# The end of an odd layer: the last recurrent item ahead of the spatial mixes, gates taken tile by tile from PSUM, output weights in eight chunks

## The chip, the cores and the metric

The kernel runs on one core of a Trainium2 chip. Its time is device time in microseconds (us). The core's engines are TensorE (PE in the profile; its weight loads are PEld), VectorE (DVE), ScalarE (ACT), GpSimd (POOL) and SyncE (SP), which issues most of the transfers. Each works through its own instructions in order and waits on semaphores for the others.

## The reference

A backbone of two layers over 1024 latent tokens and 256 context tokens of width 1024. The odd layer has two parts side by side, a bidirectional gated recurrence and a spatial gate, whose outputs go through one matrix:

```python
    for d, reverse in enumerate((False, True)):
        h_c, h_c_last = linear_scan(*lru_coeffs(xc_c, d), zero, reverse)
        h_l, _ = linear_scan(*lru_coeffs(xc, d), h_c_last, reverse)
    y_rec = (h_lat_dirs[0] + h_lat_dirs[1]).astype(gb.dtype) * jax.nn.gelu(gb)

    def spatial_gate(u, v):
        n = length // SG_CHUNK
        vb = layernorm(jax.nn.gelu(v), sg_norm_g).reshape(b, n, SG_CHUNK, SG_GROUPS, SG_GROUP_DIM)
        mixed = jnp.einsum('gij,bnjgc->bnigc', sg_w, vb) + sg_b.T[:, :, None]
        return jax.nn.gelu(u) * mixed.reshape(b, length, SG_WIDTH)

    y_lat = jnp.concatenate([y_rec, spatial_gate(u, v)], axis=-1) @ w_out
```

`lru_coeffs` makes two gates by block-diagonal products and sigmoids, and from them a decay and an input. After the mixer comes an expert-choice mixture: softmax over 16 experts, each expert takes its best 128 tokens, and their gated MLP outputs are added to the stream.

## The kernel before

Everything is f32. A product of two f32 matrices that is not small is done in three f32r products: each operand is split into a rounded part (a CAST on ScalarE) and the remainder (a subtraction on VectorE). The order on every engine is written out by hand.

In the odd layer the list `odd_order` (line 254 on) sets one order for TensorE, ScalarE and VectorE. It has eight recurrent items; item `it` has the channels `c = it // 2` and the direction `it % 2`. Each has two gate products (`ga` and `gx`, line 1966, plain f32, 1280 columns in three pieces), then, on ScalarE, two sigmoids (line 2049), a tanh and an exp, and a square root (line 2058); on VectorE, a product with the convolution (line 2137), three instructions (lines 2140 to 2143), a product with the root, and two scans. Behind each item stands a filling of other products: the jobs `gb` and `u` (lines 544 to 546, 48 products, emptied by ScalarE's GELU, line 2040), tiles of `v` (lines 581 to 583), and the mixes. Jobs use PSUM banks 0 to 2 and 3 to 5 in turn, so that a job waits until the job two before it has been emptied.

The mixes come behind `u2`: for each of 8 token tiles four products of 128 columns in plain f32 (line 1984) into bank 6 or 7. VectorE adds the bias (line 2105) and writes the sum to SBUF, and only then may the mix two further on use the bank. VectorE comes to that behind the scans of item 6. Then it multiplies the GELU of u by the sums, one column block of 1024 at a time (`dve_gate_applied`, line 2172). Item 7 and `u3` follow.

The output projection (`pe_wout`) takes a token tile in 48 products (lines 767 to 769: eight row blocks k, two halves, three products) into banks 4 and 5 or 6 and 7. It begins when the recurrent part, all gates, the rounded weights (line 1208 on ScalarE, four pieces of two row blocks), their remainders (line 1194 on VectorE) and tile 0's own split (lines 1232 and 1238) are done. The weights' place in SBUF is that of the job weights, so SyncE requests them (lines 1361 and 1363) when all jobs are done. Behind each tile VectorE multiplies by the modulation and adds the residual (lines 1258, 1260), then come a norm, transposes (line 520), the router's logits (line 785) and the softmax. After the last tile VectorE ranks the tokens and TensorE transposes the result (line 794 and 798); the experts follow. SyncE requests the first expert weights (line 1457) between the tiles' loads and stores.

## Time and profile before

| | |
|---|---|
| median of three runs | 2653.34 us (2649.62 to 2656.38) |
| profiled execution, its own time | 2649.22 us |
| span from the first to the last instruction | 2647.4 us |
| mean granted TensorE clock | 0.941 |
| TensorE busy | 2354.5 us, 89% |
| VectorE busy | 1793.8 us, 68% |
| ScalarE busy | 1417.3 us, 54% |
| share of the chain that ended last | TensorE 84%, VectorE 7%, transfers 4%, ScalarE 4% |

The span is that of the one profiled execution; all row times are counted from its start. The chain follows back, from the last instruction, what released each step. A matmul record's length overlaps with the next one's; the distance between two starts is the rate. A plain f32 product leaves two records. The granted clock is a share of 2.4 GHz: 1.00 is 2.4 GHz and 0.50 is 1.2 GHz. The odd layer's end and the projection lie between 1800 and 1990 us.

### The profile page before, as it was taken

How to read it: one execution, taken by the hardware profiler on the slowest of the kernel's cores; microseconds unless marked ns; L12 is line 12 of the kernel's file. 1: busy time of each engine (PE TensorE's matmuls, PEld its weight loads, DVE VectorE, ACT ScalarE, POOL GpSimd, SP SyncE). 2: the span in 40 equal slices, each digit the busy share in tenths (PEclk: the TensorE clock that was granted, in tenths of full speed). 3: DMA queues.
4: the chain of work that ended last, by engine and by line, in shares of the span. 5: the costliest groups of instructions: out<-in, count | busy, mean ns of one | idle time of the engine just before them, and what ended most of it. 6: DMA issues, size and time to landing. Idle time of an engine off the chain costs nothing.

```text
span 2647.4 us, 33888 instructions
## 1 busy us (share of the span) xinstructions
PE 2354.5 (89%) x13012; PEld 1791.6 (68%) x13012; DVE 1793.8 (68%) x1983; ACT 1417.3 (54%) x1435; POOL 191.8 (7%) x222
## 2 busy tenths in 40 slices
PE   5999998789739999999999969998791999999994
PEld 3787777568626666666666647776571788888883
DVE  5623222465577888878888756566557899999995
ACT  6400112565515666666656543666351777777773
POOL 0000000000010101101101010000000011111110
PEclk9899999899859999999999979999895999999997
DMA  6024545545306877877878751010543899999995
GB/s 241 24 84 133 164 149 132 224 168 210 141 28 262 283 289 289 296 295 285 306 274 284 295 166 29 28 44 20 200 152 135 322 394 390 388 388 388 387 379 182
DMA packets 194244, 585.53 MB, mean 221 GB/s; under 512 B 19560, under 2 KB 64352, under 8 KB 187616
## 3 DMA queue, kind: packets, MB, share of 16 engines
q1 hardware_dynamic: 178592, 529.61, 53.8%
q0 software_dynamic: 12336, 48.24, 6.7%
q10 hardware_dynamic: 3216, 6.29, 0.6%
q8 instruction: 70, 1.15, 0.2%
q14 instruction: 30, 0.25, 0.0%
HBM read 536.88 MB, written 47.21 MB: 221 GB/s over the span
## 4 chain that ended last, share of the span: by engine, by line
PE 84%; DVE 7%; DMA 4%; ACT 4%; issue 1%; SPq 0%; POOL 0%; ACTq 0%; POOLq 0%; DVEq 0%
PE ps L1506 14%; PE ps L1508 14%; PE ps L1507 14%; PE ps L1519 6%; PE ps L544 5%; PE ps L545 4%; PE ps L546 4%; PE ps L767 3%; PE ps L769 2%; PE ps L768 2%; PE ps L486 1%; PE ps L520 1%; PE ps L1527 1%; PE ps L581 1%; PE ps L582 1%
## 5 line engine op out<-in xcount | busy, mean ns | idle before, releaser
L1715 DVE TENSOR_TENSOR R_H_r<-R_M,R_W_r 128x2048 fp32r<-128x2048 f32 x336 | 761.3, 2288 | 148.0 <-ACT R_W_r L1620 147.9
L1620 ACT CAST R_W_r<-R_M 128x2048 fp32r<-128x2048 f32 x336 | 640.5, 1914 | 220.9 <-PE ps L1508 86.7
L1508 PE MATMUL ps<-R_W_r,R_C_r 128*128 128x512 f32 x1536 | 609.3, 397 | 0.0
L1506 PE MATMUL ps<-R_W_r,bc_r 128*128 128x512 f32 x1024 | 415.0, 405 | 13.2 <-DVE R_C_r L1733 9.5
L1507 PE MATMUL ps<-R_H_r,bc_r 128*128 128x512 f32 x1024 | 405.6, 396 | 0.0
L1508 PEld LDWEIGHTS ps<-R_W_r,R_C_r 128*128 128x128 f32 x1536 | 291.1, 190 | 66.9
L544 PE MATMUL ps<-R_H_r,R_W_r 128*128 128x512 f32 (+1 forms) x632 | 233.3, 369 | 16.6 <-DVE R_W_r L885 8.9
L1506 PEld LDWEIGHTS ps<-R_W_r,bc_r 128*128 128x128 f32 x1024 | 194.2, 190 | 70.9 <-issue 17.4
L545 PE MATMUL ps<-R_C_r,R_W_r 128*128 128x512 f32 (+1 forms) x632 | 229.3, 363 | 0.0
L546 PE MATMUL ps<-R_H_r,R_W_r 128*128 128x512 f32 (+1 forms) x632 | 228.8, 362 | 0.0
L1507 PEld LDWEIGHTS ps<-R_H_r,bc_r 128*128 128x128 f32 x1024 | 194.5, 190 | 43.2
L1506 PE MATMUL ps<-R_W_r,R_M_r 128*128 128x512 f32 x512 | 202.5, 396 | 7.0 <-DVE R_C L1805 4.5
L1507 PE MATMUL ps<-R_H_r,R_M_r 128*128 128x512 f32 x512 | 202.5, 396 | 0.0
L885 DVE TENSOR_TENSOR R_W_r<-R_W,R_W_r 128x1024 fp32r<-128x1024 f32 x41 | 49.6, 1221 | 166.6 <-ACT R_W_r L881 166.2
L544 PEld LDWEIGHTS ps<-R_H_r,R_W_r 128*128 128x128 f32 x632 | 119.7, 189 | 57.1 <-issue 30.7
L1519 PE MATMUL ps<-R_M,R_C 128*32 128x512 f32 x1344 | 154.1, 596 | 0.0
L881 ACT CAST R_W_r<-R_W 128x1024 fp32r<-128x1024 f32 x41 | 42.7, 1047 | 192.1 <-DMA R_W<-in_ev_w_in 181.3
L767 PE MATMUL ps<-R_H_r,R_M_r 128*128 128x512 f32 x288 | 117.6, 408 | 20.9 <-DVE R_C_r L1238 18.7
L546 PEld LDWEIGHTS ps<-R_H_r,R_W_r 128*128 128x128 f32 x632 | 119.7, 189 | 18.7
L545 PEld LDWEIGHTS ps<-R_C_r,R_W_r 128*128 128x128 f32 x632 | 119.9, 190 | 17.1
L1506 PEld LDWEIGHTS ps<-R_W_r,R_M_r 128*128 128x128 f32 x512 | 97.7, 191 | 40.8 <-issue 19.8
L1627 ACT ACTIVATE R_C<-ps,modc,scg 128x128 f32<-128x128 f32 x128 | 48.2, 458 | 143.7 <-PE ps L1527 72.4
(290 smaller groups left out, 3696.3 us busy)
## 6 DMA issues: line engine op xcount, KB each, us to landing
R_M<-in_moe_w_gate SPq DMA_DIRECT2D x114, 1024.0 KB, 8.2
R_M<-in_moe_w_down SPq DMA_DIRECT2D x112, 1024.0 KB, 7.7
R_M<-in_moe_w_up SPq DMA_DIRECT2D x110, 1024.0 KB, 7.4
bc<-in_ada_w SPq DMA_DIRECT2D x28, 1024.0 KB, 4.9
R_H<-in_moe_w_up SPq DMA_DIRECT2D x18, 1024.0 KB, 9.5
R_H<-in_moe_w_down SPq DMA_DIRECT2D x16, 1024.0 KB, 10.4
R_H<-in_moe_w_gate SPq DMA_DIRECT2D x14, 1024.0 KB, 10.0
R_W<-in_ev_w_in SPq DMA_DIRECT2D x25, 512.0 KB, 4.0
```

Source lines behind the costliest of these rows:

```text
L544: pe.matmul(o, wh[:, k, :], tokens_of(R_Hr, k, c0, cn), start=(k == 0), stop=False)
L545: pe.matmul(o, wh[:, k, :], tokens_of(R_Cr, k, c0, cn), start=False, stop=False)
L546: ins = pe.matmul(o, wl[:, k, :], tokens_of(R_Hr, k, c0, cn), start=False, stop=(k == KC - 1))
L767: pe.matmul(o, xh, whi_out[:, k, cs], start=(k == 0), stop=False)
L768: pe.matmul(o, xh, wlo_out[:, k, cs], start=False, stop=False)
L769: ins = pe.matmul(o, xl, whi_out[:, k, cs], start=False, stop=(k == KC - 1))
L1506: pe.matmul(o, hi[:, k, :], wh[:, kk, cs], start=(k == 0), stop=False)
L1507: pe.matmul(o, hi[:, k, :], wl[:, kk, cs], start=False, stop=False)
L1508: ins = pe.matmul(o, lo[:, k, 0:P], wh[:, kk, cs], start=False, stop=(k == KC - 1))
L1519: ins = pe.matmul(ps[32 * q:32 * q + C, cbank, :], full[:, 2 * j + kk, P:P + C], w[:, kk, c * BANK:(c + 1) * BANK], start=(j == 0), stop=( ...
L1620: nc.scalar.copy(whi[j], raw[slot + j]).then_inc(unit_high_done, 1)
L1715: nc.vector.tensor_tensor(wlo[j], raw[slot + j], whi[j], ALU.subtract).then_inc(unit_low_done, 1)
```

## The change

It changes only the odd layer's end and the projection behind it:

- the mixes stand behind item 7 and `u3`: six at the end of the list, two more between the projection's tiles 0 and 1, in other banks;
- the bias is a fifth product in each mix (a row of ones by the bias row, which is now a single row in SBUF);
- VectorE no longer adds the bias; it multiplies u by the mix straight from PSUM, one token tile at a time in two instructions of 256 elements, and tile i of the projection waits for its own gates alone;
- the output weights come as eight row blocks of 512 KB, each into a place that comes free at another time (of the convolution's output or the job weights); each is rounded and subtracted by itself, blocks 0 to 2 within items 6 and 7;
- the rounded tiles lie elsewhere, and the first three units of expert weights are requested after the projection instead of during it.

```diff
+        w1_at = [(R_M, R_Mr, 0), (R_W, R_Wr, 0), (R_W, R_Wr, 1024), (R_M, R_Mr, 2048), (R_M, R_Mr, 3072),
+                 (R_M, R_Mr, 4096), (R_W, R_Wr, 2048), (R_W, R_Wr, 5120)]
+        w1_raw = [plain[:, a:a + D] for plain, _, a in w1_at]
+        w1_lo = [rounded[:, a:a + D] for _, rounded, a in w1_at]
+        w1_hi = [R_Mr[:, 1024:2048], R_Wr[:, 3072:4096], R_Wr[:, 4096:5120]] + [R_Hr[:, D * i:D * (i + 1)] for i in range(5)]
+
+        def out_weights(l, k):
+
+            return (whi_out[:, k, :], wlo_out[:, k, :]) if l == 0 else (w1_hi[k], w1_lo[k])
...
-                [("u", 2)] + [("mix", t) for t in range(TL)], [("u", 3)]]
+                [("u", 2)], [("u", 3)] + [("mix", t) for t in range(TL - 2)]]
+        mix_bank = (6, 7, 3, 0, 1, 2, 3, 0)
...
-            if l == 1:
-                pe.wait_ge(recurrent_part_done, 1)
-                pe.wait_ge(spatial_gate_applied, TL + 4)
...
                     pe.wait_ge(mixed_high_done, r0 + i + 1)
                     pe.wait_ge(mixed_low_done, r0 + i + 1)
+                    if l == 1 and i == 1:
+                        pe.wait_ge(spatial_gate_applied, 2)
                     for k in range(KC):
                         if i >= 3 and k == 2:
                             logits_folded(i - 3)
-                        if i == 0 and k % 2 == 0:
-                            pe.wait_ge(wout_high_done, 4 * l + k // 2 + 1)
-                            pe.wait_ge(wout_low_done, 4 * l + k // 2 + 1)
+                        if i == 0 and (l == 1 or k % 2 == 0):
+                            pe.wait_ge(wout_high_done, 4 + k + 1 if l == 1 else k // 2 + 1)
+                            pe.wait_ge(wout_low_done, 4 + k + 1 if l == 1 else k // 2 + 1)
+                        wh, wl = out_weights(l, k)
...
                     ins.then_inc(projected, 1)
+                    if l == 1 and i == 0:
+                        for t in (TL - 2, TL - 1):
+                            pe.wait_ge(spatial_gate_applied, t - 3)
+                            mix_tile(pe, t)
                 if 1 <= i <= nt:
                     if l == 0 and i == 1:
                         pe.wait_ge(recip_roots_done, 10)
+                    if l == 1 and i == 1:
+                        pe.wait_ge(spatial_gate_applied, TL)
...
+        def act_w1_high(act, k):
+
+            act.wait_ge(*odd_wout_loaded[k])
+            if k == 3:
+                act.wait_ge(job_done, len(jobs))
+                act.wait_ge(v_tile_done, 2 * NT + 2 * TL)
+            nc.scalar.copy(w1_hi[k], w1_raw[k]).then_inc(wout_high_done, 1)
+
+        def dve_w1_low(dve, k):
+            dve.wait_ge(wout_high_done, 4 + k + 1)
+            nc.vector.tensor_tensor(w1_lo[k], w1_raw[k], w1_hi[k], ALU.subtract).then_inc(wout_low_done, 1)
...
                 else:
                     act.wait_ge(recurrent_part_done, 1)
-                    act.wait_ge(spatial_gate_applied, TL + 4)
+            if l == 1:
+                act.wait_ge(spatial_gate_applied, i + 1)
...
-            for c in range(1 if l == 0 else 0, 4):
-                if l == 1 and c == 2:
-                    dve_tile_low(dve, l, 0)
-                dve_wout_low(dve, l, c)
-            own.do(nc.vector.memset(affT[0:ne, :], -1.0))
+            if l == 0:
+                for c in range(1, 4):
+                    dve_wout_low(dve, c)
+                own.do(nc.vector.memset(affT[0:ne, :], -1.0))
+            else:
+                dve_gate_applied(dve, 0)
+                dve_w1_low(dve, 3)
+                dve_tile_low(dve, l, 0)
+                for k in range(4, KC):
+                    dve_w1_low(dve, k)
+                for t in range(1, 4):
+                    dve_gate_applied(dve, t)
             dve.wait_ge(gate_rows_loaded, 64 if l == 0 else 96)
             for i in range(nt + 3):
                 if i + 1 < nt:
                     dve_tile_low(dve, l, i + 1)
+                if l == 1 and i == 0:
+                    dve_gate_applied(dve, 4)
+                    dve_gate_applied(dve, 5)
                 if i < nt:
                     n = n0 + i
                     dve.wait_ge(projected, r0 + i + 1)
@@ -1258,6 +1303,10 @@
                     own.do(nc.vector.tensor_tensor(y, y, bc[:, row * D:(row + 1) * D], ALU.mult))
                     dve.wait_ge(tile_loaded[n % 2], 16 * xl_count[n])
                     nc.vector.tensor_tensor(XB[n % 2], XB[n % 2], y, ALU.add).then_inc(residual_added, 1)
+                if l == 1 and i == 0:
+                    dve_gate_applied(dve, 6)
+                    dve_gate_applied(dve, 7)
+                    own.do(nc.vector.memset(affT[0:ne, :], -1.0))
...
-            if l == 1:
-                act_weights_high(act, l, 0)
-            act_weights_high(act, l, 1)
-            if l == 1:
+            if l == 0:
+                for c in range(1, 4):
+                    act_weights_high(act, c)
+            else:
+                for k in range(3, KC):
+                    act_w1_high(act, k)
                 act_tile_high(act, l, 0)
-            act_weights_high(act, l, 2)
-            act_weights_high(act, l, 3)
...
             else:
+                def load_rows(k):
+                    sp.dma_start(w1_raw[k], w[:, k, :]).then_inc(odd_wout_loaded[k][0], 16)
+
+                sp.wait_ge(lru_item_done, 4)
+                load_rows(0)
+                sp.wait_ge(job_done, job_at[("u", 1, True)] + 1)
+                load_rows(1)
+                sp.wait_ge(lru_item_done, 6)
+                load_rows(3)
+                sp.wait_ge(job_done, job_at[("u", 2, True)] + 1)
+                load_rows(2)
+                sp.wait_ge(last_conv_read, 1)
+                load_rows(4)
+                load_rows(5)
                 sp.wait_ge(job_done, len(jobs))
-                sp.wait_ge(v_tile_done, 2 * NT + 2 * TL)
-                sp.dma_start(wout[:, 0:6, :], w[:, 0:6, :]).then_inc(wout_loaded[0], 16)
-                sp.wait_ge(lru_item_done, 8)
-                sp.dma_start(wout[:, 6:8, :], w[:, 6:8, :]).then_inc(wout_loaded[1], 16)
+                load_rows(6)
+                load_rows(7)
                 sp.wait_ge(recurrent_part_done, 1)
                 load_gate_rows(sp, 1)
             sl, sc_ = (x_rows, c_rows) if l == 0 else (xres, xres)
-            if l == 1:
-                sp.wait_ge(spatial_gate_applied, TL + 4)
...
-                if l == 1 and 1 <= i <= 2:
-                    load_first_unit(sp, l, i - 1)
                 if l == 1 and i == 7:
                     sp.wait_ge(mixed_low_done, NT + TL)
-                    for u in (2, 3, 4):
+                    for u in (3, 4):
                         load_first_unit(sp, l, u)
                 if l == 1 and i == nt:
+                    sp.wait_ge(projected, NT + TL)
+                    for u in (0, 1, 2):
+                        load_first_unit(sp, l, u)
                     sp.wait_ge(logits_done, NT + TL)
                     load_first_unit(sp, l, 5)
                 if i == 0:
...
+        def mix_tile(pe, t):
+
+            pe.matmul(ps[:, mix_bank[t], :], ones[0:1, :], sgb_row, start=True, stop=False)
+            for g in range(4):
+                ins = pe.matmul(ps[:, mix_bank[t], g * P:(g + 1) * P], vln[:, t, g * P:(g + 1) * P], sgwT[:, g, :],
+                                start=False, stop=(g == 3))
+            ins.then_inc(spatial_mixed, 1)
+
         def pe_odd(pe):
             n0 = norm0["mix1"]
             for t in range(NT):
@@ -1977,13 +2045,14 @@
                         pe.wait_ge(v_gelu_done, b - 1)
                     v_tile(pe, b, t, 1)
                 elif kind == "mix":
-                    pe.wait_ge(v_normed, TL)
-                    if b >= 2:
-                        pe.wait_ge(spatial_gate_applied, b - 1)
-                    for g in range(4):
-                        ins = pe.matmul(ps[:, 6 + b % 2, g * P:(g + 1) * P], vln[:, b, g * P:(g + 1) * P], sgwT[:, g, :],
-                                        start=True, stop=True)
-                    ins.then_inc(spatial_mixed, 1)
+                    if b == 0:
+                        pe.wait_ge(v_normed, TL)
+                        pe.wait_ge(odd_weights_loaded, 80)
+                    if b == 2:
+                        pe.wait_ge(job_emptied_by_scalar, emptied["act"][len(jobs) - 1])
+                    if b == 3:
+                        pe.wait_ge(job_emptied_by_scalar, emptied["act"][len(jobs)])
+                    mix_tile(pe, b)
...
+                        if b == 6:
+                            act_w1_high(act, 0)
+                            act_w1_high(act, 1)
+                        if b == 7:
+                            act_w1_high(act, 2)
                         act.wait_ge(lru_square_done, b + 1)
...
                 if kind == "mix":
-                    dve.wait_ge(spatial_mixed, b + 1)
-                    dve.wait_ge(odd_weights_loaded, 80)
-                    own.mark(nc.vector.tensor_tensor(vln[:, b, :].rearrange("p (g n) -> p g n", g=4),
-                                                     ps[:, 6 + b % 2, :].rearrange("p (g n) -> p g n", g=4), sgb, ALU.add))
-                    dve.wait_ge(vector_own, own.n)
-                    dve.sem_inc(spatial_gate_applied, 1)
-                    if b == TL - 1:
-                        for g in range(3):
-                            dve_gate_applied(dve, g)
                     continue
-                if (kind, b) == ("u", 3):
-                    dve_gate_applied(dve, 3)
...
                     nc.vector.tensor_scalar(TMP[2], TMP[2], 2e-35, None, ALU.max).then_inc(lru_square_done, 1)
+                    if b == 6:
+                        dve_w1_low(dve, 0)
+                    if b == 7:
+                        dve_w1_low(dve, 2)
                     dve.wait_ge(lru_root_done, b + 1)
...
-        def dve_gate_applied(dve, g):
-
-            dve.wait_ge(job_emptied_by_scalar, emptied["act"][job_at[("u", g, True)] + 1])
-            u3 = uS[g].rearrange("p (t n) -> p t n", t=TL)
-            nc.vector.tensor_tensor(u3, u3, vln[:, :, g * P:(g + 1) * P], ALU.mult).then_inc(spatial_gate_applied, 1)
+        def dve_gate_applied(dve, t):
+
+            dve.wait_ge(spatial_mixed, t + 1)
+            if t == 0:
+                dve.wait_ge(job_emptied_by_scalar, emptied["act"][len(jobs)])
+            mixed = ps[:, mix_bank[t], :].rearrange("p (h g n) -> p h g n", h=2, g=2)
+            for h, region in enumerate((R_H, R_C)):
+                u = region[:, KC * LAT:KC * T].rearrange("p (g t) -> p g t", g=2)[:, :, t * P:(t + 1) * P]
+                ins = nc.vector.tensor_tensor(u, u, mixed[:, h], ALU.mult)
+            ins.then_inc(spatial_gate_applied, 1)
```

How the rows of the engines' programs stand before and after; line numbers of the rows after are those of the changed file, where the gate products have line 2034, the jobs 564 to 566, the mixes 2007 and 2009 and the projection 787 to 789.

TensorE before, from the end of `u2` to the start of `u3`:

```order
L545 MATMUL ps<-R_C_r,R_W_r 128x512
L546 MATMUL ps<-R_H_r,R_W_r 128x512
L1984 MATMUL ps<-R_M 128x128 x32
L1966 MATMUL ps<-R_M 128x512 x2
L1966 MATMUL ps<-R_M 128x256
L1966 MATMUL ps<-R_M 128x512 x2
L1966 MATMUL ps<-R_M 128x256
L544 MATMUL ps<-R_H_r,R_W_r 128x512
```

TensorE after, at the same place:

```order
L565 MATMUL ps<-R_C_r,R_W_r 128x512
L566 MATMUL ps<-R_H_r,R_W_r 128x512
L2034 MATMUL ps<-R_M 128x512 x2
L2034 MATMUL ps<-R_M 128x256
L2034 MATMUL ps<-R_M 128x512 x2
L2034 MATMUL ps<-R_M 128x256
L564 MATMUL ps<-R_H_r,R_W_r 128x512
```

The 32 products of the mixes have left this place. TensorE after, from the end of `u3` to the start of the projection (in between stand four more pairs like the one shown):

```order
L566 MATMUL ps<-R_H_r,R_W_r 128x512
L2007 MATMUL ps<-R_M,ones 128x512
L2009 MATMUL ps<-R_M 128x128 x4
L2007 MATMUL ps<-R_M,ones 128x512
L2009 MATMUL ps<-R_M 128x128 x4
```

Here stood the projection's first product right behind `u3`; now six mixes stand between them, with a bias product in each.

VectorE before, from the end of item 7 (the product with gb) to tile 1's subtraction:

```order
L2162 TENSOR_TENSOR R_M<-R_M,bc 128x1024 [waits job_emptied_by_scalar,lru_item_done]
L2172 TENSOR_TENSOR R_C<-R_C,R_M 128x1024 [waits job_emptied_by_scalar]
L1194 TENSOR_TENSOR R_W_r<-R_W,R_H_r 128x2048 [waits wout_high_done] x2
L1238 TENSOR_TENSOR R_C_r<-R_M,R_M_r 128x4x128 [waits mixed_high_done]
L1238 TENSOR_TENSOR R_C_r<-R_H,R_M_r 128x2x128
L1238 TENSOR_TENSOR R_C_r<-R_C,R_M_r 128x2x128
L1194 TENSOR_TENSOR R_W_r<-R_W,R_H_r 128x2048 [waits wout_high_done] x2
L1248 MEMSET R_M 48x512
```

VectorE after, at the same place (2233 is the product with gb, 2247 the gate, 1242 a weight block's subtraction, 1273 a tile's):

```order
L2233 TENSOR_TENSOR R_M<-R_M,bc 128x1024 [waits job_emptied_by_scalar,lru_item_done]
L2247 TENSOR_TENSOR R_H<-R_H,ps 128x2x128 [waits job_emptied_by_scalar,spatial_mixed]
L2247 TENSOR_TENSOR R_C<-R_C,ps 128x2x128
L1242 TENSOR_TENSOR R_M_r<-R_M,R_H_r 128x1024 [waits wout_high_done]
L1273 TENSOR_TENSOR R_C_r<-R_M,R_H_r 128x4x128 [waits mixed_high_done]
L1273 TENSOR_TENSOR R_C_r<-R_H,R_H_r 128x2x128
L1273 TENSOR_TENSOR R_C_r<-R_C,R_H_r 128x2x128
L1242 TENSOR_TENSOR R_M_r<-R_M,R_H_r 128x1024 [waits wout_high_done] x2
L1242 TENSOR_TENSOR R_W_r<-R_W,R_H_r 128x1024 [waits wout_high_done] x2
L2247 TENSOR_TENSOR R_H<-R_H,ps 128x2x128 [waits spatial_mixed]
L2247 TENSOR_TENSOR R_C<-R_C,ps 128x2x128
```

Five weight blocks of eight are left behind item 7, tile 0's split stands ahead of four of them, and the gates of single tiles take the place of whole column blocks.

ScalarE after, in item 6 between the exp (2125) and the next gate product's sigmoid; before, nothing stood between the exp and the root's table load:

```order
L2125 ACTIVATE R_W<-R_W,lruc 128x1280
L1238 CAST R_M_r<-R_M 128x1024 [waits wout_loaded0]
L1238 CAST R_W_r<-R_W 128x1024 [waits unit_loaded0]
L2132 ACT_TABLE_LOAD
L2132 ACTIVATE R_W<-R_W 128x1280 [waits lru_square_done]
L2109 ACT_TABLE_LOAD
L2109 ACTIVATE R_C<-ps 128x1024 [waits job_done]
```

## Rows read from the trace of the kernel before

**Rows 1.** Chain of waits, 1800 to 1900 us: start, length, what.

```profile
1807.09 5.59 DMA R_W<-in_od_w_in
...
1829.69 4.54 PE ps L1984 x24
...
1837.46 4.30 PE ps L1966 x12
...
1852.69 10.62 DMA R_W<-in_od_w_out
...
1869.76 1.28 DVE R_C_r L1238 x3
```

**Rows 2.** TensorE in order of time: start, length, instruction, idle before it.

```profile
95.64 4.65 PE L608 MATMUL ps<-bc 32*128 32x512 f32 x10
...
1763.17 0.47 PE L544 MATMUL ps<-R_H_r,R_W_r 128*128 128x512 f32 x1 [3.68 <-DVE R_W_r L885]
...
1824.66 1.95 PE L1984 MATMUL ps<-R_M 128*128 128x128 f32 x16
1829.69 0.55 PE L1984 MATMUL ps<-R_M 128*128 128x128 f32 x1 [3.08 <-DVEq L2108]
...
1841.41 0.58 PE L544 MATMUL ps<-R_H_r,R_W_r 128*128 128x512 f32 x1
...
1871.40 0.77 PE L767 MATMUL ps<-R_H_r,R_M_r 128*128 128x512 f32 x1 [18.73 <-DVE R_C_r L1238]
...
1877.49 0.39 PE L769 MATMUL ps<-R_H_r,R_C_r 128*128 128x512 f32 x1
...
1896.11 1.03 PE L520 MATMUL ps<-ident,R_W 128*128 128x128 f32 x8
```

**Rows 3.** ScalarE in order of time, 1811 to 1868 us.

```profile
1811.22 1.03 ACT L881 CAST R_W_r<-R_W 128x1024 fp32r<-128x1024 f32 x1
...
1823.00 1.27 ACT L2058 ACTIVATE R_W<-R_W 128x1280 f32<-128x1280 f32 x1 [2.65 <-DVE R_W L2143]
...
1825.58 1.02 ACT L2040 ACTIVATE R_C<-ps 128x1024 f32<-128x1024 f32 x1
1828.98 1.28 ACT L2049 ACT_TABLE_LOAD   x1 [2.38 <-DVE R_M L2150]
...
1841.80 1.33 ACT L2049 ACTIVATE R_W<-ps,vcol 128x1280 f32<-128x1280 f32 x1 [0.82 <-PE ps L1966]
...
1866.94 0.61 ACT L1232 CAST R_M_r<-R_M 128x512 fp32r<-128x512 f32 x1
...
1867.77 0.40 ACT L1232 CAST R_M_r<-R_C 128x256 fp32r<-128x256 f32 x1
```

**Rows 4.** VectorE in order of time, 1824 to 1886 us.

```profile
1824.30 1.49 DVE L2145 TENSOR_TENSOR R_W<-R_W 128x1280 f32<-128x1280 f32 x1 [1.34 <-ACT R_W L2058]
...
1828.82 0.67 DVE L2105 TENSOR_TENSOR R_M<-ps,R_M 128x512 f32<-128x512 f32 x1
...
1858.34 1.23 DVE L2162 TENSOR_TENSOR R_M<-R_M,bc 128x1024 f32<-128x1024 f32 x1
...
1870.28 0.42 DVE L1238 TENSOR_TENSOR R_C_r<-R_H,R_M_r 128x256 fp32r<-128x256 f32 x1
...
1885.43 1.23 DVE L1258 TENSOR_TENSOR ps<-ps,bc 128x1024 f32<-128x1024 f32 x1 [8.06 <-PE ps L769]
```

**Rows 5.** Windows: stretch, length, busy per engine, granted clock, DMA share, GB/s.

```profile
1830.00:1835.00 5.00, 4.96 (x30) 4.80 (x30) 2.48 (x4) 0.27 (x1) 0.00 (x0) 0.69 0.00 0
...
1860.00:1865.00 5.00, 0.00 (x0) 0.00 (x0) 0.70 (x1) 1.66 (x1) 0.00 (x0) 0.50 1.02 416
```

**Rows 6.** Transfers: job weights of the odd layer (eight, 512 KB), second output-weight load.

```profile
DMA to landing us min/median/max: 3.9/4.1/5.6
R_W<-in_od_w_out SPq DMA_DIRECT2D x1, 1024.0 KB, 7.5
```

**Rows 7.** TensorE in order of time: the transposes behind the ranking.

```profile
2023.96 0.34 PE L798 MATMUL ps<-ident,tkg 48*128 48x48 f32 x1 [35.95 <-DVE tkg L1291]
```

49 lines of the change are left out of this document (28 added, 21 removed).

## The prediction

> **What bounds the kernel now.** I read the page's slices first (TensorE at nine tenths or more almost everywhere, with holes between the stages), then the chain of waits over the end of the odd layer, then each engine's order of time there. The reader is to see three holes in front of the output projection. First, TensorE does two spatial mixes in 1.95 us and then stands for 3.08 us, because the third mix needs a PSUM bank that VectorE frees only after the scans of recurrent item 6 [rows 2]; VectorE's first bias addition starts at 1828.82 [rows 4]. Second, the six other mixes run from 1829.69, and the gate products of item 7 start only at 1837.46, in line behind them [rows 1]. ScalarE, which takes those products through the sigmoids, had had its table ready since 1830.26 and takes the second of them at 1841.80 [rows 3]. Third, after the last product job (u3, from 1841.41 to 1852.69), TensorE stands for 18.7 us: 3 MB of output weights take 10.62 us to land, ScalarE and VectorE split the first chunks and the first tile, and the projection starts at 1871.40 [rows 1, 2]. It starts at half clock: the granted clock is 0.50 in the last part of that hole [rows 5]. Tile 0 ends shortly before VectorE takes it at 1885.43 [rows 4], and tile 1 ends at 1896.11 [rows 2]. From there on TensorE has no hole until the ranking; the tiles follow each other at its own pace, so what the end of tile 1 gains, the kernel gains.
>
> **Item 7 ahead of the mixes.** Item 6 is not touched up to its scans. ScalarE's table load for item 7 is released at 1828.98 [rows 3], as before; 1.28 us of table load and 1.33 us of sigmoid give 1831.6. The gate products themselves (4.5 us, two jobs) now stand right behind u2, which ends near 1824.5; the second waits for ScalarE's pass over u2, which ends at 1825.58 + 1.02 = 1826.6 [rows 3], and is done near 1829.1. They are ready in time. u3 shares its banks with the first gate product, so it starts when the first sigmoid is done: 1831.65. It took 1852.69 - 1841.41 = 11.3 us [rows 1, 2] and ends at 1842.9.
>
> **Mixes.** Two take 1.95 us at full clock, so 0.98 us each [rows 2]. Each gets one more product: a row of ones by the bias row, 512 columns in plain f32. The trace has none with one partition. The gate products need 4.30 us on the chain for 12 records of which 8 have 512 columns and 4 have 256 [rows 1], 0.43 to 0.45 us for 512 columns, and 10 records with only 32 partitions and 512 columns took 4.65 us [rows 2], the same rate; so fewer partitions save nothing, and two records make 0.9 us. Bounds: nothing, and twice that. I take 0.9, by the nearest row. A mix is then 1.87 us; six are 11.2 us and end at 1854.1. Their banks hold nobody up: the third needs the second sigmoid (1833.0), the fourth ScalarE's pass over u3 (about 1844.5).
>
> **Projection.** Tile 0 at full clock is what tile 1 took between 1885.2 and 1896.11, 10.9 us [rows 2, 4]: 1865.0. Two more mixes, 3.7 us: 1868.7. Tile 1: 1879.6. Against 1896.11 that is 16.5 us. What is moved off and onto this path: the bias additions (8 of 0.67 us) and the wide gate products on VectorE go, 16 products of 256 elements replace them, at about 0.42 us each by the subtraction of the same width [rows 4]; reading PSUM could make it 0.5. Twelve of the sixteen stand between item 7 and tile 1's needs.
>
> **What is late next.** The second sigmoid of item 7 moves from 1841.80 to 1831.6, so the recurrent part ends at 1858.34 + 1.23 - 10.2 = 1849.4 [rows 4]. Then VectorE multiplies the gate of tile 0 (0.85 us, 1850.2), ScalarE rounds tile 0 (1.2 us from the first to the last of three casts [rows 3], 1851.6), VectorE subtracts (1.28 us [rows 1], 1852.9). That is 1.2 us before the mixes end, so the mixes lead, but barely: mixes cheaper by more than 1.2 us gain nothing more at this place. Of the weights, chunks 3 to 7 are split there: five casts on ScalarE of 1.03 us [rows 3] from 1844.5 on, and subtractions of about 1.2 us, as the product of the same width [rows 4], the last done at about 1857.7, while TensorE wants chunk 7 at 1854.1 + 7 x 1.36 = 1863.6. Chunks 6 and 7 are requested when u3 is done, 1842.9; 512 KB loads landed in 3.9 to 5.6 us [rows 6], so 1848.5, and behind the casts of 3 to 5 they cost about nothing. If they took 7.5 us, as the second, 1 MB weight load did [rows 6], ScalarE would round tile 0 only from 1852.5 on and TensorE would lose 0.3 us. The gates of tiles 1 to 3 come next on VectorE (1860.3), then tile 1's subtraction (1861.6), needed at 1868.7. The gates of tiles 6 and 7 stand ahead of the norm of tile 0; done near 1869.6, norm near 1871, needed at 1879.6.
>
> **Edits at nothing.** The casts of chunks 0 and 1 lie in ScalarE's 2.65 us of idle time ahead of item 6's root [rows 3]: 2.1 us, slack 0.6. The subtraction of chunk 0 lies in VectorE's 1.34 us [rows 4] with 1.2 us: slack 0.1. In item 7 one cast and one subtraction lie in the same places. Without that cover (rows not landed by 1819), each us of lateness moves the whole chain by one. They are requested at about 1807.5, 11 us earlier. The requests of expert weights 0 to 2 go from early in the projection to its end. SyncE is then held for the last tile, with nothing behind it but those. They and the others queued there are 6.5 MB, at the 416 GB/s of [rows 5] 16 us, against 35.95 us in which TensorE waits for the ranking [rows 7]; cost nothing.
>
> The ≥1 MiB per DMA that the Trainium skill asks for ("DMA: Bandwidth & Descriptors", section "Rules for kernel authors") speaks against eight loads of 512 KB in place of 3 MB and 1 MB. By it the sum would change only in chunks 6 and 7, by the 0.3 us above.
>
> **The sum.** The profiled execution took 2649.2 us, 1.8 more than its span. Minus 16.5: 2632.7. The median of the three runs is 2653.3, 4.1 above the profiled one; the same 16.5 us off it is 2636.8, rounded to 2637, which I forecast.
>
> **Rivals.**
> 1. The new loads get ahead of u3's weights. Chunks 0, 1 and 3 (1.5 MB) are requested right behind the weights of u2 and u3, and ScalarE rounds u3's in line ahead of item 6's second sigmoid; that load is on the chain, 5.59 us [rows 1]. If the five share, u3's lands after 2.5 MB rather than 1 MB: 1.5 MB at 416 GB/s is 3.8 us more, 2640.6. Against it: of the last eight such loads, some of them requested in pairs, most took 4.1 us and the last of a pair 5.6 [rows 6], as if served one after the other.
> 2. The bias products cost other than 0.9 us. At nothing, the mixes end at 1848.8, tile 0 waits for 1852.9, and tile 1 ends at 1876.6: 19.5 us gained, 2633.8. At twice the price the eight cost 7.1 us more: 2643.9.
> 3. The clock. TensorE stands for 2.5 us before u3. After 3.08 us the granted clock of the next 5 us was 0.69, and three mixes took 4.54 instead of 2.93 us [rows 1, 5]; after 3.68 us at 1763.17 the next product came at the full rate's length, 0.47 us [rows 2]. A short fall costs 1.6 us, 2638.4. If all of u3 went at half clock (1.2 in place of 2.4 GHz), 11.3 us are lost, and 5.2 remain: 2648, no change that can be measured.
> 4. Slower: the same, but the clock stays low through u3, the mixes and both tiles, in which the f32 mixes take the place of dense work. That is 48 us of full-clock work, doubled: 31.5 us slower, 2685. It decides once more than 16.5 us of that work is done at half clock. For it: in the trace the low clock follows a hole. Against it: after 18.7 us without work the projection was at full rate again within 6 us, at 1877.5.
>
> Of the clock the Trainium skill ("TensorE: Matmul & The Clock Gate", section "Why this matters for your kernels") says that idle gaps between bursts of matmuls bring the low clock back; by this rule the 18.7 us hole goes and with it the slow start, which the sum has by tile 0 at 10.9 us, and the gap of 2.5 us decides between my forecast and rival 3.
>
> **How the numbers follow.** Forecast, with row times as they are: 0.62 (its own range 2632 to 2641, from the spread of the three runs). Rival 1: 0.10. Rival 2: cheap 0.07, dear 0.04. Rival 3: short 0.07, long 0.06. Rival 4: 0.04. The range runs from 2629 (cheap, less the spread of the runs) to 2647; it leaves out rival 4, the long fall and the tails, under 2 in 10. What can be told from no change is 0.3%, 8 us: below 2645.4 is faster, and all but the long fall, rival 4 and a tail lie there: 0.89, 0.07 and 0.04.
>
> **What would show it.** In the profile of the changed kernel, counted from the moment when u2 ends: u3's first product 7 us after; no hole of TensorE over 3 us until the ranking; a bias product of 0.9 us; six mixes in 11.2 us; the first product of the projection within 0.5 us of the last mix; the recurrent part done 4.7 us before it; granted clock 1.00 all through both tiles; tile 1 ending 16.5 us earlier. A wait of ScalarE for a DMA ahead of item 6's root, or the projection's first product released by VectorE more than a microsecond after the mixes, would make it wrong.

## The result: 6.6 us faster where 16.5 were forecast

The changed kernel takes 2645.2 us in the median of 20 runs (2640.5 to 2651.4), the kernel before 2652.4 (2644.7 to 2656.4, 20 runs). The ratio is 0.9975 with a 95% interval from 0.9968 to 0.9982. By the ratio that is 6.6 us faster, 4.8 to 8.5; the two medians are 7.2 us apart. The time lies inside the forecast range of 2629 to 2647 us, but the gain is 6.6 us instead of 16.5. The forecast called 0.3%, 8 us, the least that can be told from no change; the 0.25% measured here lies just under it, and even the near end of the interval, 4.8 us, is a gain.

The profiled execution has a span of 2643.1 us. These are its TensorE rows, in order of time: start, duration of the group, line, operation, tiles, and in brackets the idle time before it and what ended that. u3 is L564, the bias product L2007, the four products of a mix L2009, the norm's transposes behind tile 1 L540.

```profile
1810.03 4.46 PE L2034 MATMUL ps<-R_M 128*128 128x512 f32 x12
...
1835.02 0.50 PE L564 MATMUL ps<-R_H_r,R_W_r 128*128 128x512 f32 x1 [2.38 <-ACT R_W L2118]
...
1847.75 1.12 PE L2007 MATMUL ps<-R_M,ones 1*128 1x512 f32 x2
1848.80 1.16 PE L2009 MATMUL ps<-R_M 128*128 128x128 f32 x8
...
1894.58 1.03 PE L540 MATMUL ps<-ident,R_W 128*128 128x128 f32 x8
```

The order does what it should: item 7's gate products stand right behind u2, u3 starts 6.8 us after u2's end at 1828.2, and the mixes follow it without a hole. The 18.73 us hole of [rows 2] is gone. But the mixes are dear. The chain of waits (start, duration, what) over them:

```profile
1847.82 1.05 PE ps L2007 x2
1848.87 1.09 PE ps L2009 x8
...
1853.14 2.00 PE ps L2009 x8
1855.15 2.00 PE ps L2007 x2
...
1865.16 2.01 PE ps L2009 x8
1867.17 0.43 PE ps L787
```

A mix costs 1.05 + 1.09 us instead of the 1.87 of the forecast, and from the four products of the third mix on every group takes 2.0 us. The granted clock says why. Columns of this view: stretch, its length, then the busy time of TensorE, its weight loads, VectorE, ScalarE and GpSimd with their counts, the granted clock, the busy share of the DMA engines, GB/s.

```profile
1836.00:1840.00 4.00, 4.00 (x12) 3.13 (x12) 1.49 (x1) 3.95 (x4) 0.00 (x0) 0.57 0.27 71
1840.00:1848.00 8.00, 8.00 (x36) 6.38 (x35) 7.38 (x7) 5.18 (x6) 0.00 (x0) 1.00 0.24 98
1848.00:1852.00 4.00, 4.00 (x20) 2.27 (x19) 3.93 (x3) 3.70 (x4) 0.00 (x0) 1.00 0.80 261
...
1854.00:1868.00 14.00, 14.00 (x39) 8.62 (x38) 11.08 (x21) 2.98 (x7) 0.00 (x0) 0.50 0.48 150
1868.00:1872.00 4.00, 4.00 (x15) 3.17 (x14) 0.00 (x0) 0.00 (x0) 0.00 (x0) 0.73 0.00 0
```

TensorE is busy in every microsecond of these stretches, and yet the clock falls to half speed (1.2 of 2.4 GHz) in the third of the six mixes, near 1853, and stays there until 1870, when tile 0 has begun. There is another dip, earlier, in u3's first microseconds, behind the 2.38 us wait.

From the first product of item 6's gates to the end of tile 1, which I call the stage below, it is 84.6 us (1810.03 to 1894.58); before it was 89.6, from 1806.49, where item 6's gate products began, to 1896.11 [rows 2]. So the profile has 5.1 us for the stage. In this execution it starts 3.5 us later than before, and what follows tile 1 is 2.8 us shorter. Both vary: over the profiles of the changed kernel and its variants below, whose instructions there are all but the same, the stage starts between 1804.6 and 1811.3 us, and what follows tile 1 takes 747.6 to 751.5 us (more on this in the last section).

### The profile page after: what moved, and what is told of

It is laid out like the page before. It is cut to its first block, busy times and chain, and to the rows that moved or that the text cites. A ratio compares the mean times of both kernels' runs of the same rounds, so it can differ in the third digit from the quotient of the medians.

```text
span 2643.1 us, 33927 instructions
## 1 busy us (share of the span) xinstructions
PE 2364.7 (89%) x13028; PEld 1793.3 (68%) x13028; DVE 1790.3 (68%) x1991; ACT 1418.3 (54%) x1439; POOL 195.3 (7%) x222
## 4 chain that ended last, share of the span: by engine, by line
PE 84%; DVE 7%; DMA 4%; ACT 3%; issue 1%; SPq 0%; POOL 0%; ACTq 0%; POOLq 0%; DVEq 0%
PE ps L1566 14%; PE ps L1568 13%; PE ps L1567 13%; PE ps L1579 6%; PE ps L564 5%; PE ps L565 5%; PE ps L566 5%; PE ps L787 3%; PE ps L789 2%; PE ps L788 2%; PE ps L506 1%; PE ps L540 1%; PE ps L1587 1%; PE ps L601 1%; PE ps L603 1%
## 5 line engine op out<-in xcount | busy, mean ns | idle before, releaser
L564 PE MATMUL ps<-R_H_r,R_W_r 128*128 128x512 f32 (+1 forms) x632 | 234.9, 372 | 19.0 <-DVE R_W_r L911 8.8
L1566 PEld LDWEIGHTS ps<-R_W_r,bc_r 128*128 128x128 f32 x1024 | 193.4, 189 | 71.9 <-issue 17.2
L1567 PE MATMUL ps<-R_H_r,R_M_r 128*128 128x512 f32 x512 | 201.9, 394 | 0.0
L564 PEld LDWEIGHTS ps<-R_H_r,R_W_r 128*128 128x128 f32 x632 | 120.7, 191 | 60.2 <-issue 30.7
L1775 DVE TENSOR_TENSOR R_H_r<-R_H,R_W_r 128x2048 fp32r<-128x2048 f32 x48 | 109.8, 2287 | 14.2 <-ACT R_W_r L1680 14.1
## 6 DMA issues: line engine op xcount, KB each, us to landing
R_H<-in_moe_w_up SPq DMA_DIRECT2D x18, 1024.0 KB, 10.2
```

The source lines that it names most:

```text
L564: pe.matmul(o, wh[:, k, :], tokens_of(R_Hr, k, c0, cn), start=(k == 0), stop=False)
L1566: pe.matmul(o, hi[:, k, :], wh[:, kk, cs], start=(k == 0), stop=False)
L1567: pe.matmul(o, hi[:, k, :], wl[:, kk, cs], start=False, stop=False)
L1775: nc.vector.tensor_tensor(wlo[j], raw[slot + j], whi[j], ALU.subtract).then_inc(unit_low_done, 1)
```

## The experiments

The theory after the result: the bias product over one partition is what costs, in itself, in the products behind it, and by the clock. Rivals: any plain f32 product in such number lets the clock fall; or the wait before u3 does; or the new places of weights and gates hold something up. Each ratio below is against the kernel before on the same chip, with its 95% interval. Stages are read as above. A diff is against the nearest kernel, whose line is the one with the minus: the changed kernel, or the one with 128 or with 32 partitions.

**The bias over 128 partitions.** The bias row goes to all partitions and is multiplied by the identity; columns, order and everything else stay.

```diff
-        sgb_row = R_M[0:1, 14336:14848]
+        sgb_row = R_M[:, 14336:14848]
-            pe.matmul(ps[:, mix_bank[t], :], ones[0:1, :], sgb_row, start=True, stop=False)
+            pe.matmul(ps[:, mix_bank[t], :], ident[:, :], sgb_row, start=True, stop=False)
```

> As the changed kernel, but the bias product of each mix has 128 partitions (the identity by the bias broadcast to all partitions) instead of one; same 512 columns, so same length at the same clock. In the changed kernel the granted clock fell to 0.50 after the third bias product and stayed there for 16 us, the six mixes took 19.4 us. Theory one-partition (a product that uses one of 128 partitions does not hold the clock up): the clock stays 1.00, the six mixes take 12.9 us (6 x 2.15) and the time falls by about 8 us below the changed kernel, 2637 by the medians. Theory plain-f32 (any long row of the small plain f32 products lets it fall): the six mixes take 17 to 20 us again and the time is that of the changed kernel, 2645.

Measured: 2632.7 us, ratio 0.9939 (0.9922 to 0.9957), 16 us under before. The same kernel once more, on another chip, where 15 to 18 us were expected: 2634.1 us, 0.9940 (0.9924 to 0.9956), 15.9 us. The TensorE rows of the first, and its granted clock:

```profile
1835.85 0.50 PE L564 MATMUL ps<-R_H_r,R_W_r 128*128 128x512 f32 x1 [2.40 <-ACT R_W L2118]
...
1846.86 1.02 PE L2007 MATMUL ps<-R_M,ident 128*128 128x512 f32 x2
1847.72 1.05 PE L2009 MATMUL ps<-R_M 128*128 128x128 f32 x8
1848.61 1.02 PE L2007 MATMUL ps<-R_M,ident 128*128 128x512 f32 x2
...
1882.69 1.03 PE L540 MATMUL ps<-ident,R_W 128*128 128x128 f32 x8
```

```profile
1846.00:1858.00 12.00, 12.00 (x68) 8.89 (x67) 11.44 (x14) 8.66 (x11) 0.00 (x0) 1.00 0.43 165
1854.00:1868.00 14.00, 14.00 (x68) 11.22 (x67) 11.84 (x22) 2.46 (x6) 0.00 (x0) 1.00 0.43 155
```

One edit gives back the forecast's gain. From start to start the bias product is 0.86 us instead of 1.05, the four behind it 0.89 instead of 1.09, a mix 1.75, and the clock is 1.00 throughout. The same 512 columns of plain f32 in the same place do not lower it, so that rival falls. The clock is as the theory had it; the gain is larger than it said (2637 us, six mixes in 12.9 us), for the six mixes took 10.5 us. It had taken the longer products for a matter of 512 columns, and they too came with the one partition. From item 6's gates to tile 1's end it is 71.9 us, and 73.5 in the second profile of this kernel.

**No bias at all.** The bias product is left out, and with it the bias of the spatial mixing.

```diff
-            pe.matmul(ps[:, mix_bank[t], :], ones[0:1, :], sgb_row, start=True, stop=False)
-                ins = pe.matmul(..., start=False, stop=(g == 3))
+                ins = pe.matmul(..., start=True, stop=True)
```

> As the changed kernel, but the bias is left out of the computation: each mix has its four products only. Theory one-partition: clock 1.00, six mixes in about 6.5 us (1.09 each), the projection's first product then waits for VectorE, and the time falls by 10 to 13 us below the changed kernel (2633 to 2635). Theory plain-f32: the mixes fall to 0.50 within 6 us too, or the first tile runs at 0.50; 6.5 to 10 us for the mixes and 2637 to 2640.

Measured: 2632.4 us, ratio 0.9938 (0.9921 to 0.9955).

```profile
1843.76 5.52 PE L2008 MATMUL ps<-R_M 128*128 128x128 f32 x48
1853.42 0.77 PE L787 MATMUL ps<-R_M_r,R_H_r 128*128 128x512 f32 x1 [4.15 <-issue]
```

Six mixes take 5.5 us, five less than with 128 partitions, and no gain shows in the time: TensorE waits 4.15 us for tile 0, and starts it at half clock (0.77 us for the first product against 0.47). In brackets "issue" means that the profile names no releaser; VectorE ended tile 0's subtraction at 1853.2, just before. So the bias at 128 partitions costs next to nothing here, for it lies beside the recurrence's tail on VectorE.

**The bias on VectorE.** VectorE adds it in PSUM ahead of each gate, TensorE only mixes.

```diff
+            nc.vector.tensor_tensor(ps[:, mix_bank[t], :], ps[:, mix_bank[t], :], sgb, ALU.add)
```

> As the changed kernel, but VectorE adds the bias in PSUM (512 elements, 0.69 us, the bias broadcast to 128 partitions as before the change) ahead of the gate product of each tile, and the mix has four products. Theory one-partition: six mixes in 6.5 us at 1.00, ending near 1854.5 in the changed kernel's time; the projection then waits for VectorE and ScalarE (tile 0's subtraction ended at 1857.1), no later than 1858; tile 1 ends 8 to 11 us earlier than in the changed kernel, 2635 to 2637. Theory plain-f32: as e2, 2637 to 2641.

Measured: 2633.8 us, ratio 0.9945 (0.9928 to 0.9962): a third way without one-partition products, and the same time. An addition takes 0.69 us, the wait ahead of tile 0 is longer, and the stage 72.3 us. That is 12.3 us less than in the changed kernel, and better than the 8 to 11 us expected (2635 to 2637 us).

```profile
1851.59 0.77 PE L787 MATMUL ps<-R_M_r,R_H_r 128*128 128x512 f32 x1 [5.41 <-issue]
```

**Two of the mixes ahead of u3.** Order only; the bias product has one partition, as in the changed kernel.

```diff
-                [("u", 2)], [("u", 3)] + [("mix", t) for t in range(TL - 2)]]
+                [("u", 2)], [("mix", 0), ("mix", 1), ("u", 3)] + [("mix", t) for t in range(2, TL - 2)]]
```

> As the changed kernel, but mixes 0 and 1 stand between item 7's gate products and u3, where TensorE stood for 2.4 us and after which u3 ran at 0.57 of the clock for 4 us. One-partition bias products as in the changed kernel. Theory one-partition: u3 starts 1.5 to 2 us later but runs at 1.00 (11.3 instead of 12.7 us); the four mixes left take 8.6 us at full clock or up to 14 us if the clock falls after the second; gain over the changed kernel 2 to 7 us. Theory plain-f32: the same, as only four are in a row. Theory that the idle gap ahead of u3 is what brings the clock down later in the mixes: the clock stays at 1.00 throughout, mixes 8.6 us.

Measured: 2636.6 us, ratio 0.9950 (0.9934 to 0.9967). The wait is filled, and the clock falls with no idle time near it, in the second mix and again in the fourth:

```profile
1833.87 1.12 PE L2007 MATMUL ps<-R_M,ones 1*128 1x512 f32 x2
1834.92 1.97 PE L2009 MATMUL ps<-R_M 128*128 128x128 f32 x8
...
1851.71 1.72 PE L2009 MATMUL ps<-R_M 128*128 128x128 f32 x8
1853.37 2.07 PE L2007 MATMUL ps<-R_M,ones 1*128 1x512 f32 x2
```

So the wait before u3 is not the cause. In between the clock comes back while u3 runs (1.00 from 1839 to 1848), and it is low from 1852 to 1862 where the changed kernel has 1853 to 1870; this order's stage is 80.3 us against 84.6. The clock falls a third time in mix 7, between tiles 0 and 1.

**Thirty-two partitions.** The bias product contracts over 32 partitions of the broadcast row (the bias enters 32 times over).

```diff
-            pe.matmul(ps[:, mix_bank[t], :], ident[:, :], sgb_row, start=True, stop=False)
+            pe.matmul(ps[:, mix_bank[t], :], ones[0:32, :], sgb_row[0:32, :], start=True, stop=False)
```

> The bias product contracts over 32 partitions instead of one or 128 (the bias enters 32 times over, so this kernel's output is not the reference's). Theory, that the number of contracted partitions is what let the clock fall and lengthened the product and the four behind it: something between the two kernels, since 32 partitions are a quarter of the array: product 0.86 to 1.05 us, mix 1.75 to 2.15 us at full clock; if a quarter of the array is enough for the clock, six mixes take 10.5 to 12.9 us and the time is 2633 to 2636 us; if not, the clock is at 0.50 from about the third mix and the time is 2641 to 2645 us. Rival, that the price hangs on the one-partition operand's form alone (its row stride or its read by one port): all as with 128 partitions, 0.86 us, 10.5 us, clock 1.00, 2633 us.

Measured: 2636.1 us, ratio 0.9951 (0.9932 to 0.9970).

```profile
1848.07 1.12 PE L2007 MATMUL ps<-R_M,ones 32*128 32x512 f32 x2
1849.12 1.16 PE L2009 MATMUL ps<-R_M 128*128 128x128 f32 x8
...
1848.00:1861.00 13.00, 13.00 (x62) 7.78 (x62) 11.44 (x14) 6.97 (x9) 0.00 (x0) 1.00 0.73 245
```

This separates the two costs. The lengths are those of the one-partition kernel, 1.05 and 1.09 us, but the clock is 1.00 over all six mixes. The ones are here too, so it is not they that lower it. Of the three counts tried, 1 and 32 bring 0.4 us a mix, and only 1 brings the fall of the clock.

**The bias products in pairs.** Two kernels issue the bias products of two tiles one behind the other, then the eight products of their mixes: one with 32 partitions (the bias again enters 32 times over), one with one partition. The diff shows the first; in both, the waits for the banks of two tiles stand ahead of the first of them.

```diff
-            pe.matmul(ps[:, mix_bank[t], :], ones[0:32, :], sgb_row[0:32, :], start=True, stop=False)
+            if t % 2 == 0:
+                for b in (t, t + 1):
+                    pe.matmul(ps[:, mix_bank[b], :], ones[0:32, :], sgb_row[0:32, :], start=True, stop=False)
```

> The kernel with the bias product over 32 partitions (the bias enters 32 times over), with the bias products of two tiles issued one behind the other and then the eight products of their mixes, so that products of 32 and of 128 partitions meet half as often. There a product took 1.05 us and the four behind it 1.09, against 0.86 and 0.89 with 128 partitions: 0.4 us more a mix. Theory, that this extra arises where the partition count changes (ten records with 32 partitions in one run took 0.45 us each, the rate of 128): 0.4 us a pair instead of 0.8, a pair takes 3.9 us instead of 4.3 and the six mixes 11.7 instead of 12.9: 2635 us, 1.6 us under the kernel without pairs in the stage. Rival, that each product over 32 partitions and each product behind it is longer in itself: 4.3 us a pair, 12.9 for the six.

> The same pairs, with the one-partition bias product of the changed kernel: the same computation and result as there, only the order of products differs. Two theories of the clock: if one-partition products lower it by the share of time that they take, the share is as before (about half) and the clock falls again in the second to fourth mix: six mixes in 17 to 19 us, 2642 to 2645 us. If it is the alternation of one and of 128 partitions that lowers it, it stays at 1.00 or falls later: 11.7 to 14 us, 2635 to 2638 us.

Measured, with 32: 2636.4 us, ratio 0.9958 (0.9941 to 0.9974), too near its like for the times to tell them apart. The rows do:

```profile
1843.88 1.98 PE L2009 MATMUL ps<-R_M,ones 32*128 32x512 f32 x4
1845.79 2.05 PE L2011 MATMUL ps<-R_M 128*128 128x128 f32 x16
```

A pair takes 1.91 + 1.98 = 3.89 us, as the theory has it: 3.5 with 128 partitions, and 0.4 once a pair instead of once a mix. The extra arises where products of few and of 128 partitions meet. The clock is 1.00 over all these mixes.

With one partition: 2635.5 us, ratio 0.9955 (0.9939 to 0.9972). It computes what the changed kernel does, with the same products, in another order.

```profile
1843.93 1.98 PE L2009 MATMUL ps<-R_M,ones 1*128 1x512 f32 x4
1845.84 3.44 PE L2011 MATMUL ps<-R_M 128*128 128x128 f32 x16
...
1855.21 2.65 PE L2011 MATMUL ps<-R_M 128*128 128x128 f32 x16
```

```profile
1845.00:1849.00 4.00, 4.00 (x19) 3.22 (x17) 3.93 (x4) 2.99 (x5) 0.00 (x0) 0.66 0.73 258
1857.00:1861.00 4.00, 4.00 (x15) 3.31 (x14) 3.96 (x10) 1.23 (x3) 0.00 (x0) 0.64 0.00 1
```

The clock falls in the first pair and again at the end of the third, and from 1850 to 1856 it is 1.00. The six mixes take 13.9 us, not the 17 to 19 of the first theory. That and the time lie in the range of the second (11.7 to 14 us, 2635 to 2638), but the clock neither stayed up nor fell later: it fell in the first pair, sooner than in the changed kernel. The one-partition products have the same share of the time as in the changed kernel (1.91 of 3.89 us, 1.05 of 2.14), so that share alone does not decide how long the clock stays low. What does is left open. The median lies near that of the 32-partition pairs, though the stage is 78.3 us against their 75.2; intervals of some 4 us each way hide that.

**One partition in three mixes only**, 128 in the five others.

```diff
+            if t < 3:
+                pe.matmul(ps[:, mix_bank[t], :], ones[0:1, :], sgb_row[0:1, :], start=True, stop=False)
+            else:
                 pe.matmul(ps[:, mix_bank[t], :], ident[:, :], sgb_row, start=True, stop=False)
```

> As with the bias product over 128 partitions, but for tiles 0 to 2 it has one partition again, as in the changed kernel; for tiles 3 to 7 it keeps 128. In the changed kernel the clock was at 0.50 from the third mix on. Theory, that the one-partition products alone let the clock fall: it falls at the third mix at the latest and is back at 1.00 within about 3 us of the first mix with 128 partitions (the dips in u3 lasted that long); the three mixes take 2.15 + 2.15 + 3.1 to 4.1 us, the next three 1.75 to 3.5 each at first, and 1.75 at the end: the six take 14 to 17 us instead of 10.5: 2636 to 2640 us. Rival, that once it is low plain f32 products with 128 partitions do not raise it: all later mixes at 3.5 us each, tile 0 beginning at half clock, the six take 18 to 19 us: 2641 to 2643 us.

Measured: 2637.7 us, ratio 0.9953 (0.9938 to 0.9969).

```profile
1848.83 1.12 PE L2008 MATMUL ps<-R_M,ones 1*128 1x512 f32 x2
1849.88 1.64 PE L2012 MATMUL ps<-R_M 128*128 128x128 f32 x8
1851.31 1.91 PE L2010 MATMUL ps<-R_M,ident 128*128 128x512 f32 x2
1853.01 1.44 PE L2012 MATMUL ps<-R_M 128*128 128x128 f32 x8
1854.29 1.02 PE L2010 MATMUL ps<-R_M,ident 128*128 128x512 f32 x2
```

The clock falls in the third mix, as in the changed kernel, and is back by the fifth. So it comes back under plain f32 products with 128 partitions, and the rival, that it does not, falls. In the changed kernel, where one-partition products went on in every mix, it stayed low; the pairs above show that it can come back even while they go on. The six mixes took 13.2 us, under the 14 to 17 expected.

**Weights late.** As with the bias over 128 partitions, but all chunks are requested when u3 is done, and rounded and subtracted behind item 7; ScalarE rounds tile 0 ahead of chunks 4 to 7. The diff shows the requests alone.

```diff
-                sp.wait_ge(lru_item_done, 4)
-                load_rows(0)
...
+                for k in (0, 1, 2, 3, 4, 5, 6, 7):
+                    load_rows(k)
```

> As with the bias product over 128 partitions, but all eight chunks of the output weights are requested only when u3 is done, and their roundings and subtractions stand behind item 7; everything else, the order of TensorE's work included, is as it was. It prices the early chunks alone. Theory (the early chunks are needed once the recurrence's end is hidden under u3 and the mixes): a chunk pair took 5.4 us to land with little beside it, eight chunks of 512 KB at 416 GB/s take about 10 us, the four that tile 0 needs first about 5 to 7 us after u3's end, the roundings of 1.0 us and subtractions of 0.6 to 1.1 us each behind them: tile 0's first product about where it was (10.5 us after u3's end) or up to 2 us later, its later chunks arriving 1 us apart against 1.3 us that TensorE takes for one: 0 to 4 us lost, 2633 to 2637 us. Rival (the weights' timing is worth most of the change): ScalarE and VectorE, which still have the recurrence's tail, begin the chunks only behind it and behind the gates, tile 0 starts 4 to 8 us later, with gaps between its chunks and a low clock in them: 2638 to 2645 us.

Measured: 2632.6 us, ratio 0.9932 (0.9912 to 0.9953). By the profile tile 0 starts behind a wait, the clock low soon after (0.66 from 1855 to 1860), and the stage is 76.2 us, against 71.9 and 73.5 in the two profiles of the kernel it was made from (u3 ran without a dip here and in the first of these):

```profile
1855.01 0.47 PE L787 MATMUL ps<-R_M_r,R_H_r 128*128 128x512 f32 x1 [2.60 <-issue]
```

The timed runs do not show that loss (1.5 us less than their like, in intervals some 5 us wide each way). What the early chunks are worth stays open, between nothing and about 4 us.

**Mix 0 in the wait before u3**, 128 partitions, and tile 0 rounded ahead of chunks 6 and 7. The diff shows the first of the two moves.

```diff
-                [("u", 2)], [("u", 3)] + [("mix", t) for t in range(TL - 2)]]
+                [("u", 2)], [("mix", 0), ("u", 3)] + [("mix", t) for t in range(1, TL - 2)]]
```

> The kernel of the 128-partition bias product (2632.7 us in its own call), with two moves: the mix of tile 0 stands between item 7's gate products and u3, where TensorE waited 2.40 us for ScalarE to empty PSUM, and ScalarE rounds tile 0 behind chunks 3 to 5, ahead of chunks 6 and 7. Theory, that TensorE's own work is what sets the end here: the wait ahead of u3 shrinks by what mix 0 takes (1.75 us), five mixes of 1.75 us follow u3, tile 0's first product comes 8.8 to 9.2 us after u3's end instead of 10.5, and tile 1 ends 1.5 to 1.8 us earlier: 2631 us, 2630 to 2632, with the granted clock at 1.00 through u3. Rival, that the roundings and subtractions of tile 0 come last once the mixes are shorter: a wait of 0.5 to 2 us ahead of tile 0, no gain, 2632 to 2634 us.

Measured: 2629.6 us (2624.7 to 2633.7), ratio 0.9928 (0.9911 to 0.9946), against 2634.1 of the kernel without these moves on the same chip.

```profile
1829.12 1.02 PE L2009 MATMUL ps<-R_M,ident 128*128 128x512 f32 x2
1831.73 0.50 PE L564 MATMUL ps<-R_H_r,R_W_r 128*128 128x512 f32 x1 [0.69 <-ACT R_W L2120]
...
1852.94 0.47 PE L787 MATMUL ps<-R_M_r,R_H_r 128*128 128x512 f32 x1 [1.25 <-issue]
```

u3 runs without a dip, and tile 0 starts 10.2 us after u3's end (10.5 without the moves), now behind a wait of 1.25 us: the wait is the one that the rival named, since the recurrence's tail has become the last. The start of tile 0 is 0.3 us earlier where 1.3 to 1.7 were expected. It has the lowest median of this study, 4.5 us under its like, but these rows show only 0.3 us, and 1.6 us where the other kernel's u3 has a dip; the rest lies inside the two intervals (0.9911 to 0.9946 against 0.9924 to 0.9956).

**Mixes 0 and 1 in the waits before u2 and u3**, and tile 0's subtraction ahead of chunk 3's.

```diff
-                [("u", 2)], [("mix", 0), ("u", 3)] + [("mix", t) for t in range(1, TL - 2)]]
+                [("mix", 0), ("u", 2)], [("mix", 1), ("u", 3)] + [("mix", t) for t in range(2, TL - 2)]]
```

> The kernel with mix 0 in front of u3 (2629.6 us), with two more moves: mix 0 in front of u2, where TensorE waited 2.71 us for u2's weights, mix 1 in front of u3, and VectorE subtracts tile 0's rounding ahead of chunk 3's. Theory: TensorE's mixes behind u3 shrink from five to four (7.0 us), tile 0 then starts as soon as VectorE has tile 0's low part, 1.2 us earlier than before since chunk 3's subtraction has gone behind it; tile 0 starts 8.5 to 9 us after u3's end instead of 10.2, with a wait of 1.5 to 2 us for VectorE: 1.2 to 1.7 us earlier, 2628 us, 2626.5 to 2629.5. Rival: tile 0's later chunks, chunk 3 first, come late instead and the gain is given back inside tile 0, or the longer wait brings a dip of the clock: no gain, 2629.5 to 2632 us.

Measured: 2637.1 us, ratio 0.9942 (0.9928 to 0.9956), on a chip where the kernel before took 2652.8 us: no gain over mix 0 alone (0.9928).

```profile
1858.41 0.77 PE L787 MATMUL ps<-R_M_r,R_H_r 128*128 128x512 f32 x1 [2.83 <-issue]
```

This is the rival's second form, a longer wait with a dip. Tile 0 again starts 10.2 us after u3, behind VectorE, and now from half clock; the stage is 74.0 us, 2.3 longer than with mix 0 alone. The path is the recurrence's tail, the gate of tile 0 and its rounding, and an emptier TensorE only waits longer for it. Moving chunk 3's subtraction away brought nothing, for VectorE then stood 1.35 us waiting for ScalarE's rounding of tile 0.

## Why the prediction was wrong, point by point

The sum was 16.5 us; the stage in the profile gives 5.1. The step that failed is the mixes: a bias product sized at 0.9 us with nothing said of what one partition does to its neighbours, and a clock of 1.00 taken for all six. Term by term, from item 6's gate products on:

- **Up to u3's start: right.** 25.0 us, 25.2 by the forecast's moments. u3 came 6.8 us after u2's end (7 forecast).
- **u3, 11.3 us: missed by 1.5.** It took 12.8 (1835.02 to 1847.82), with the clock at 0.57 from 1836 to 1840. This is rival 3's short fall, 1.6 us, at its place and price.
- **Bias product, 0.9 us, "so fewer partitions save nothing": failed.** It was sized from gate products with 128 partitions and from ten records with 32 [rows 2], which run at one rate. But those ten stand in one run, and here each product stands between products of 128 partitions: 1.05 us, and 1.09 for the four behind it, which were to take 0.98. The pairs showed that it is this change of the partition count that costs. 2.14 instead of 1.87 us a mix is 1.6 us over six.
- **Six mixes in 11.2 us, clock 1.00 throughout: missed by 8.2, the largest term.** They took 19.4. Beyond the 1.6 us just told, 6.5 us are half clock from the third mix on. Rival 4 had a low clock in the mixes, but for plain f32 work as such and after a hole; with 128 partitions the same work ran at 1.00. The mechanism, one-partition products, stood in neither the forecast nor a rival, and the bounds of the bias product (nothing, and twice 0.9) did not reach it, for they priced a product and not what it does to the clock. Rival 2's dear end, 7.1 us more, came near in size by accident. In the one-partition kernels the clock fell with no hole near, so the forecast's account of the clock, which looked for holes alone, had no place for it.
- **Tile 0, 10.9 us: missed by 1.5**, because it began at the mixes' low clock; mixes 6 and 7 took 4.3 instead of 3.7 us; tile 1 10.7 as against 10.9. Missing are thus 1.5 + 8.2 + 1.5 + 0.6, less 0.2 each for u3's start and tile 1: 11.4 us, and 16.5 - 11.4 = 5.1.
- **The recurrent part 4.7 us ahead of the projection's first product: its moment was right, the distance not.** It ended at 1852.6, 24.4 us after u2's end near 1828.2 (24.9 forecast); the projection came 14.6 us later because the mixes were long.

```profile
1851.39 1.22 DVE L2233 TENSOR_TENSOR R_M<-R_M,bc 128x1024 f32<-128x1024 f32 x1
...
1856.72 0.42 DVE L1273 TENSOR_TENSOR R_C_r<-R_C,R_H_r 128x256 fp32r<-128x256 f32 x1
```

- **A gate of two products of 0.42 us, and tile 0 rounded ahead of the mixes' end: right.** 0.41 each; the subtraction ended at 1857.1. The prediction also said that mixes cheaper by more than 1.2 us gain nothing more here. The two kernels without the bias product in the mixes bear it out: theirs were 5 us cheaper than with 128 partitions, and TensorE waited 4.15 and 5.41 us. The 1.2 us itself was not measured.
- **Casts and subtractions of the early chunks at nothing: right.** ScalarE still had 0.76 us of idle time ahead of item 6's root, and VectorE 0.21 us behind its own subtraction; from the last of VectorE's three instructions to the product with the root it is 2.17 us, as before.

```profile
1826.35 1.28 ACT L2132 ACTIVATE R_W<-R_W 128x1280 f32<-128x1280 f32 x1 [0.76 <-DVE R_W L2210]
```

- **Rival 1, new loads ahead of u3's weights: did not come.** The last of them landed in 5.39 us on the chain, 5.59 before [rows 1].

```profile
1810.64 5.39 DMA R_W<-in_od_w_in
```

- **"TensorE has no hole until the ranking": wrong by one hole that changes nothing.** Before the last tile's transposes it stands for 3.22 us, before and after alike. From tile 1 to the ranking the gain is handed on: the transposes behind it start 1.5 us earlier, as tile 1's end does, and behind the same wait (35.96 us, 35.95 before), so the later requests of expert weights cost nothing up to there.

So order, weights and gates together were sized about rightly, as the kernel with 128 partitions shows by gaining 16 us; the mixes with a one-partition bias product were not. It does not prove each term: what the early weights are worth is open, and in that kernel u3 and the mixes were 1 us shorter than the forecast had them. The chance of 0.89 for faster by over 0.3% rested on it, and the measured 0.25% lies just on the other side.

## What to carry to other kernels

A bias or a constant brought into PSUM by a product over one partition is not a small product: among products of 128 partitions, give it all 128 too (broadcast the row, multiply by the identity) or leave it to an engine with time. If it has to stay at one, issue such products one behind the other and price the result by a trace. When TensorE is busy without a gap and the groups still double in length, read the granted clock of that stretch and look at how many partitions its products have. And price a new form of instruction by what follows it too, here four products that each grew with it.
